# Channel mixing ahead of token pooling, and a new order of the first MLP products

### What does this kernel compute?

```python
def pool_mixer(h, w, scale):                    # windows 2, 4, 8, 16: one for each 256 channels
    cs = concatenate([zeros, cumsum(h, axis=1)], axis=1)
    for g, win in enumerate(POOL_WINDOWS):
        lo, hi = maximum(t - win // 2, 0), minimum(t + win // 2, S)
        outs.append((cs[hi] - cs[lo]) / (hi - lo) - h)          # of the group's channels
    d = stack(outs, axis=2)
    return einsum('bsgc,gce->bsge', d, w).reshape(B, S, D) * scale

x = x + pool_mixer(rms_norm(x, norm_mix_g), pool_w, pool_scale)
a = relu(rms_norm(x, norm_mlp_g) @ w_up)
x = x + (a * a) @ w_down
return rms_norm(x, final_norm_g)
```

### Which lines change?

Tokens are no longer loaded as row tiles. `x_turned` carries the halos (352 columns), and its windows are loaded alternately with `pool_w`. The mixer's gain is multiplied into `pool_w`; x is multiplied by it first, in fp32 for windows 0 and 1 and as three fp32r products of high and low parts for windows 2 and 3 (`mix`), which gives tokens on the partitions. Squares are taken in the turned layout, added on VectorE and summed over partitions by TensorE (`sum_squares`). The norm then scales the mixed rows on their way out of PSUM (`scale_mixed`), and a fp32 matmul with the unscaled band pools them (`pool_out`). Units 0 and 1 multiply all high parts of h2 first and its low parts last (`first_part`); unit 2 multiplies low weights last. Fifteen warm-up matmuls become nine. The diff, cut to its core; of the lines taken out most are left to the listing above:

```diff
 PARTS = tuple(n // CORES for n in SEQS)
+COLS = T + 4 * HALO
...
+WHOLE = WINDOWS // 2
+SUMS_AT = 400
...
-WARM_UP = 15
+WARM_UP = 9
...
+            first_band = room("first_band", [P, WINDOWS, OUT])
...
+            pw_full = room("pw_full", [P, WHOLE, CT, WC])
+            pw_hi = room("pw_hi", [P, WINDOWS - WHOLE, CT, WC], f32r)
+            pw_lo = room("pw_lo", [P, WINDOWS - WHOLE, CT, WC], f32r)
+            x_hi = room("x_hi", [P, WINDOWS - WHOLE, CT, COLS], f32r)
+            x_lo = room("x_lo", [P, WINDOWS - WHOLE, CT, COLS], f32r)
+            squares = room("squares", [P, WINDOWS, CT, COLS])
...
+            mixed = rooms.enter_context(nc.sbuf_tensor("mixed", [P, TILES, D], f32))
...
+            xt = rooms.enter_context(nc.sbuf_tensor("xt", [P, DT, COLS], f32))
...
+        def tokens(i):
+            return slice(i * OUT, i * OUT + P)
+        def mixed_bank(w, i):
+            return ps[:, 2 + w // 2 * TILES + i, w % 2 * WC:(w % 2 + 1) * WC]
+        def mixed_pair(pair, i):
+            return ps[:, 2 + pair * TILES + i, :]
+        def pair_rows(pair, i):
+            return mixed[:, i, pair * 2 * WC:(pair + 1) * 2 * WC]
...
+        sums_x = ps[:, 0, SUMS_AT:SUMS_AT + TILES]
...
+        ACT_SCALES = ((0, 2), (0,))
+        DVE_SCALES = ((1,), (1, 2))
...
-            load_rows(0)
+            for w in range(WINDOWS):
+                load_turned(w)
+                load_pool_w(w)
             sp.dma_start(edges[:, :, :], edge_bands).then_inc(edges_in, 16)
-            load_rows(1)
-            load_rows(2)
-            load_pool_w(0)
-            load_pool_w(1)
-            load_turned(0)
             load_w(0)
-            load_pool_w(2)
-            load_turned(1)
-            load_pool_w(3)
-            load_turned(2)
             load_w(1)
-            load_turned(3)
             for u in range(2, RAW):
                 load_w(u)
...
+            def square_x(w, cols):
+                nc.scalar.activation(squares[:, w, cols, :], xt[:, w * CT:(w + 1) * CT, :][:, cols, :], ACT.Square,
+                                     scale=D ** -0.5).then_inc(x_squared_act, 1)
+            def gain_pool_w(w):
+                act.wait_ge(pw_in[w], 16)
+                if w < WHOLE:
+                    nc.scalar.activation(pw_full[:, w, 0, :], pw_raw[:, w, 0, :], ACT.Copy,
+                                         scale=g_mix[:, w * CT:w * CT + 1]).then_inc(pw_act, 1)
+                else:
+                    for c in range(CT):
+                        nc.scalar.activation(pw_hi[:, w - WHOLE, c, :], pw_raw[:, w, c, :], ACT.Copy,
+                                             scale=g_mix[:, w * CT + c:w * CT + c + 1]).then_inc(pw_act, 1)
+            def split_x(w):
+                nc.scalar.copy(x_hi[:, w - WHOLE, :, :], xt[:, w * CT:(w + 1) * CT, :]).then_inc(x_hi_done, 1)
+            def scale_mixed(pair):
+                act.wait_ge(rs_x_done, 1)
+                for i in ACT_SCALES[pair]:
+                    act.wait_ge(mixed_done, (2 * pair + 1) * TILES + i + 1)
+                    nc.scalar.activation(pair_rows(pair, i), mixed_pair(pair, i), ACT.Copy,
+                                         scale=rs_x[:, i:i + 1]).then_inc(scaled_act, 1)
...
+            act.dma_start(gain[:, :, :], gains).then_inc(gain_in, 16)
             act.wait_ge(const_set, CONSTS)
             nc.scalar.activation(warm[:, :], ones[:, 0:1], ACT.Square)
...
+            both = slice(0, CT)
+            act.wait_ge(xt_in[0], 16)
+            square_x(0, both)
             act.wait_ge(gain_in, 16)
+            gain_pool_w(0)
+            act.wait_ge(xt_in[1], 16)
+            square_x(1, both)
+            gain_pool_w(1)
+            act.wait_ge(xt_in[2], 16)
+            split_x(2)
+            gain_pool_w(2)
+            square_x(2, both)
+            act.wait_ge(xt_in[3], 16)
+            square_x(3, slice(0, 1))
+            split_x(3)
+            gain_pool_w(3)
+            scale_mixed(0)
+            scale_mixed(1)
             split_w(0)
             split_h2(0)
             split_h2(1)
+            split_h2(2)
             split_w(1)
-            split_h2(2)
             split_h2(3)
             split_w(2)
...
+            def gain_pool_w(w):
+                dve.wait_ge(pw_in[w], 16)
+                if w < WHOLE:
+                    nc.vector.tensor_scalar(pw_full[:, w, 1, :], pw_raw[:, w, 1, :], g_mix[:, w * CT + 1:w * CT + 2],
+                                            None, ALU.mult).then_inc(pw_dve, 1)
+                else:
+                    for c in range(CT):
+                        dve.wait_ge(pw_act, WHOLE + (w - WHOLE) * CT + c + 1)
+                        nc.vector.scalar_tensor_tensor(pw_lo[:, w - WHOLE, c, :], pw_raw[:, w, c, :],
+                                                       g_mix[:, w * CT + c:w * CT + c + 1],
+                                                       pw_hi[:, w - WHOLE, c, :].bitcast(f32),
+                                                       ALU.mult, ALU.subtract).then_inc(pw_dve, 1)
+            def split_x(w):
+                dve.wait_ge(x_hi_done, w - WHOLE + 1)
+                nc.vector.tensor_tensor(x_lo[:, w - WHOLE, :, :], xt[:, w * CT:(w + 1) * CT, :],
+                                        x_hi[:, w - WHOLE, :, :].bitcast(f32), ALU.subtract).then_inc(x_lo_done, 1)
+            def scale_mixed(pair):
+                dve.wait_ge(rs_x_done, 1)
+                for i in DVE_SCALES[pair]:
+                    dve.wait_ge(mixed_done, (2 * pair + 1) * TILES + i + 1)
+                    nc.vector.tensor_scalar(pair_rows(pair, i), mixed_pair(pair, i), rs_x[:, i:i + 1], None,
+                                            ALU.mult).then_inc(scaled_dve, 1)
+            def add_squares(out, a, b, n):
+                if n > 1:
+                    dve.wait_ge(x_added, n - 1)
+                nc.vector.tensor_tensor(out, a, b, ALU.add).then_inc(x_added, 1)
             def add_pooled(w, es=range(CT)):
                 dve.wait_ge(xt_in[w], 16)
                 for d in (w * CT + e for e in es):
                     dve.wait_ge(pooled, d + 1)
+                    nc.vector.scalar_tensor_tensor(x1[:, d, :], mixer_bank(d), scale[:, d:d + 1],
+                                                   xt[:, d, HALO:HALO + T],
                                                    ALU.mult, ALU.add).then_inc(x1_done, 1)
...
             nc.vector.tensor_tensor(first_band[:, :, EDGE:], in_window[:, :, EDGE:],
                                     own_row[:, EDGE:].unsqueeze(1).to_broadcast([P, WINDOWS, OUT - EDGE]),
                                     ALU.subtract).then_inc(first_band_done, 1)
             dve.wait_ge(gain_in, 16)
+            gain_pool_w(0)
+            gain_pool_w(1)
+            dve.wait_ge(x_squared_act, 2)
+            add_squares(squares[:, 0, :, :], squares[:, 0, :, :], squares[:, 1, :, :], 1)
+            split_x(2)
+            gain_pool_w(2)
+            dve.wait_ge(x_squared_act, 3)
+            add_squares(squares[:, 0, :, :], squares[:, 0, :, :], squares[:, 2, :, :], 2)
+            add_squares(squares[:, 0, 0, :], squares[:, 0, 0, :], squares[:, 0, 1, :], 3)
+            dve.wait_ge(xt_in[3], 16)
+            nc.vector.scalar_tensor_tensor(squares[:, 3, 1, :], xt[:, DT - 1, :], 1.0 / D, xt[:, DT - 1, :],
+                                           ALU.mult, ALU.mult).then_inc(x_squared_dve, 1)
+            dve.wait_ge(x_squared_act, 4)
+            dve.wait_ge(x_squared_dve, 1)
+            add_squares(squares[:, 3, 0, :], squares[:, 3, 0, :], squares[:, 3, 1, :], 4)
+            add_squares(squares[:, 0, 0, :], squares[:, 0, 0, :], squares[:, 3, 0, :], 5)
+            split_x(3)
+            gain_pool_w(3)
+            dve.wait_ge(x_summed, TILES)
+            nc.vector.tensor_scalar(me_x[:, :], sums_x, EPS, None, ALU.add).then_inc(me_x_done, 1)
+            scale_mixed(0)
+            scale_mixed(1)
+            add_pooled(0)
+            add_pooled(1)
+            split_w(0)
+            add_pooled(2)
+            add_pooled(3)
+            split_w(1)
             for w in range(WINDOWS):
-            split_h2(0)
-            split_h2(1)
...
+            nc.gpsimd.tensor_copy(last_band[:, :, END + EDGE:END + PARTS[1] - EDGE],
+                                  inner[:, :, END + EDGE:END + PARTS[1] - EDGE]).then_inc(last_band_made, 1)
+            pool.wait_ge(me_x_done, 1)
+            nc.gpsimd.tensor_tensor(rs_x[:, :], me_x[:, :], power[:, :], ALU.pow).then_inc(rs_x_done, 1)
+            pool.wait_ge(edges_in, 16)
+            nc.gpsimd.tensor_copy(first_band[:, :, 0:EDGE], edges[:, :, 0:EDGE]).then_inc(first_band_done, 1)
...
+            def first_part(u, w, kind):
+                dst = unit_bank(u)
+                if kind == "high by low":
+                    pe.wait_ge(h2_lo_done, CT * (w + 1))
+                else:
+                    pe.wait_ge(h2_hi_done, CT * (w + 1))
```

(171 more changed lines are left out.)

98 lines of the change are left out of this document (4 added, 94 removed).

### What does the profiler show before the change?

The page is one execution under the profiler, slowest core; times in us unless marked ns, Lnnn a source line. Parts: engine busy times, 40 slices in busy tenths (PEclk is TensorE's granted clock), DMA queues, the critical chain, the costliest instruction groups (busy, mean ns, idle before and its releaser), DMA issues.

```text
span 260.0 us, 4060 instructions; the slowest of 8 cores (257.5 to 260.0 us)
## 1 busy us (share of the span) xinstructions
PE 250.8 (96%) x1666; PEld 246.8 (95%) x1666; DVE 134.6 (52%) x201; ACT 124.4 (48%) x202; POOL 4.6 (2%) x15
## 2 busy tenths in 40 slices
PE   8599999999999999999999999999999999999992
PEld 8587999999999999999999999999999999999981
DVE  5359936338677766655556543243535343534014
ACT  3265785545777765666655334342334343323110
POOL 2200000000000000000000000000000000000011
PEclk9979999999999999999999999999999999999996
DMA  7999496433544434454544344444444453300005
GB/s 165 295 308 318 124 262 210 156 124 130 158 163 162 146 127 147 147 164 161 161 124 138 147 163 161 164 146 133 136 153 161 163 158 124 127 0 0 3 0 202
DMA packets 11970, 39.20 MB, mean 151 GB/s; under 512 B 1456, under 2 KB 1712, under 8 KB 11952
## 3 DMA queue, kind: packets, MB, share of 16 engines
q1 hardware_dynamic: 11664, 38.43, 46.2%
q10 hardware_dynamic: 288, 0.52, 0.5%
HBM read 37.63 MB, written 1.31 MB: 150 GB/s over the span
## 4 chain that ended last, share of the span: by engine, by line
PE 93%; DMA 3%; DVE 1%; issue 1%; ACT 0%; SPq 0%; DVEq 0%; POOL 0%
PE ps L618 29%; PE ps L620 29%; PE ps L619 29%; PE ps L631 3%; DMA x_rows<-x_tiles 3%; PE ps L647 2%; DVE result L570 1%; ACT junk L315 0%; PE ps L682 0%; DVEq L82 0%; POOL rs_x L578 0%; PE ps L675 0%; PE ps L680 0%; SPq L278 0%; PE ps L689 0%
## 5 line engine op out<-in xcount | busy, mean ns | idle before, releaser
L413 DVE TENSOR_TENSOR w_lo<-w_raw,w_hi 128x1024 fp32r<-128x1024 f32 x64 | 78.1, 1225 | 97.0 <-ACT w_hi L309 97.0
L309 ACT CAST w_hi<-w_raw 128x1024 fp32r<-128x1024 f32 x64 | 66.8, 1045 | 91.2 <-PE ps L620 91.1
L618 PE MATMUL ps<-h_hi,w_hi 128*128 128x320 f32 x256 | 79.7, 311 | 0.0
L620 PE MATMUL ps<-a_hi,w_lo 128*128 128x320 f32 x256 | 79.2, 309 | 0.0
L618 PE MATMUL ps<-a_hi,w_hi 128*128 128x320 f32 x256 | 79.2, 309 | 0.0
L619 PE MATMUL ps<-a_lo,w_hi 128*128 128x320 f32 x256 | 79.2, 309 | 0.0
L620 PE MATMUL ps<-h_hi,w_lo 128*128 128x320 f32 x256 | 79.1, 309 | 0.0
L619 PE MATMUL ps<-h_lo,w_hi 128*128 128x320 f32 x256 | 79.1, 309 | 0.0
L618 PEld LDWEIGHTS ps<-h_hi,w_hi 128*128 128x128 f32 x256 | 48.1, 188 | 0.4 <-issue 0.2
L619 PEld LDWEIGHTS ps<-h_lo,w_hi 128*128 128x128 f32 x256 | 48.1, 188 | 0.2
L618 PEld LDWEIGHTS ps<-a_hi,w_hi 128*128 128x128 f32 x256 | 48.1, 188 | 0.0
(11 more groups left out here) (65 smaller groups left out, 96.1 us busy)
## 6 DMA issues: line engine op xcount, KB each, us to landing
w_raw<-weights SPq DMA_DIRECT2D x64, 512.0 KB, 3.3
x_rows<-x_tiles SPq DMA_DIRECT2D x3, 512.0 KB, 7.7
xt<-x_turned SPq DMA_DIRECT2D x4, 320.0 KB, 10.5
pw_raw<-pool_w SPq DMA_DIRECT2D x4, 256.0 KB, 9.4
out<-result SPq DMA_DIRECT2D x3, 256.0 KB, 2.2
out<-result ACTq DMA_DIRECT2D x2, 256.0 KB, 2.3
edges<-edge_bands SPq DMA_DIRECT2D x1, 64.0 KB, 3.3
ident<-ident_in SPq DMA_DIRECT2D x1, 64.0 KB, 14.9
```

What stands on the lines that cost most here:

```text
L309: nc.scalar.copy(w_hi[:, u % SPLIT, :, :], w_raw[:, u % RAW, :, :]).then_inc(w_hi_done, 1)
L413: nc.vector.tensor_tensor(w_lo[:, u % SPLIT, :, :], w_raw[:, u % RAW, :, :], w_hi[:, u % SPLIT, :, :].bitcast(f32), ALU.subtract).then_inc ...
L618: nc.tensor.matmul(dst, hi, b_hi, start=(opens and j == 0), stop=False)
L620: last = nc.tensor.matmul(dst, lo, b_hi, start=False, stop=(ends and j == DT - 1))
```

### How fast was the old version?

| what | before |
|---|---|
| time, median of 2 runs | 262.56 us |
| the profiled execution's own time, slowest core | 261.85 us |
| span of the profiled core (core 4) | 260.0 us |
| spans of the eight cores | 257.5 to 260.0 us |
| busy: TensorE, VectorE, ScalarE, GpSimd | 250.8, 134.6, 124.4, 4.6 us |
| chain that ended last: L618, L619, L620 (MLP products) | 29%, 29%, 29% |
| chain: L631 (pool_out), x_rows loads, L647 (banding) | 3%, 3%, 2% |
| DMA moved | 39.20 MB |

### What was predicted before the run?

TensorE was taken as the bound, with about 225.7 us of MLP matmuls unchanged; the head would close unit 1 at 30.3 to 32.5 us against 32.6, gaining 0.1 to 2.3 us. Forecast 260.9 us, range 258.4 to 263.0 us.

### Did it help?

Change in run time: +0.98%.

| what | before | after |
|---|---|---|
| time, median | 261.83 us (12 runs) | 264.77 us (13 runs) |
| ratio | | 1.0098, 95% interval 1.0071 to 1.0125 |
| span of the profiled, slowest core | 260.0 us (core 4) | 262.7 us (core 7) |
| last norm ready, that core | 13.10 us | 19.25 us |
| unit 1 closes, that core | 33.0 us | 35.8 us |

The kernel became about 1% slower.

What follows compares the result with a forecast made beforehand.

Steps and rivals of the forecast that it cites:

- Only the head, up to the end of the second MLP unit, can move: Before the MLP and its units 0 and 1: only this part changes; before the change unit 1 ends near 32.6 us.
- All of x and pool_w in between 11.5 and 13.5 us: Head loads: the 2.5 MB of x_turned and pool_w that mixing needs land between 11.5 and 13.5 us.
- three mixes in the shadow of the loads: Mixer in the head: three of the four mixes hide behind loads.
- The last mix (window 3's product with pool_w) ends at 16.5 to 18.3 us: Mixer in the head: the last mix waits for its splits on ScalarE and VectorE, ending at 16.5 to 18.3 us.
- Norm scaling follows the mix at once: Between last mix and pooling: norm scaling comes next, with no wait for the norm and no time of its own.
- TensorE through pooling at 23 to 25 us: End of the mixer: norm scaling and 24 pooling matmuls, 5.5 to 8 us, bring TensorE to 23 to 25 us.
- VectorE's 11.2 us of x1 sums, weight splits and low parts: VectorE behind the scaling: eight x1 sums, two weight splits, eight low parts, 11.2 us, until 29.7 to 31.5 us.
- With the low parts of h2 multiplied last, TensorE works through that chain: MLP units 0 and 1: TensorE works during VectorE's chain, closing unit 1 at 30.3 to 32.5 us, gaining 0.1 to 2.3 us.
- The way to a slower time, loads landing together near 14 us: Head loads interleave: mixing bunches up at low clock, VectorE's chain starts about 3 us later, time about 264.5 us.
- the fear that it falls in the mixer: Mixer in the head: waits between mixes may lower the clock and give back part of the 0.1 to 2.3 us gain.

### Why was the prediction wrong?

The main cause: the change puts the norm between the two products of the mixer, and the sum of squares that it needs puts 3.0 us of VectorE work, four additions and one square, between the splits of windows 2 and 3. The norm is ready at 19.25 us instead of 13.10 us on the slowest core. With that work left out (a norm of two of the eight channel tiles) it was ready 2.1 us earlier (16.8 against 18.9 us, medians), the median span of the cores of clock 0.975 and over fell from 261.4 to 258.7 us, by 2.2 us among cores of like clock (0.988 and over), and an execution with all cores so took 261.28 us, against 261.68 us for the kernel before. Among cores of like clock 0.7 of the 2.9 us between the two kernels are left, and no run takes them apart. What follows the norm did get shorter: to the end of the second MLP unit it is 16.5 us instead of 19.9 us. Later by 6.15 us and shorter by 3.4 us makes 2.75 us, and the span grew by 2.7 us.

- Only the head, up to the end of the second MLP unit, can move: right. From the second unit's end to the end of the span it was 226.8 to 227.2 us on every core of both kernels. On the slowest core that unit ended at 35.8 us, against 33.0 us before (not 32.6 us).
- All of x and pool_w in between 11.5 and 13.5 us, three mixes in the shadow of the loads: nearly right. On the slowest core window 2's pool_w was in at 11.97 us and window 3's, the last, at 13.7 us, on the eight cores at 13.6 to 14.9 us. Two mixes were over by then; the third ran from 13.6 to 15.9 us. It matters little: with the MLP's weight loads held back, the last of x and pool_w was in at 12.5 to 13.4 us, and the median span moved by only 0.25 us.
- The last mix (window 3's product with pool_w) ends at 16.5 to 18.3 us: this is the step that failed. It ended at 21.7 us on the slowest core and at 20.3 to 20.9 us on the four cores whose clock did not fall. The prediction counted splits and mixing, and gave the sum of squares no term, although the diff puts five additions into VectorE's queue, four of them and a square of its own ahead of window 3's split. These ran from 13.58 to 16.6 us, the split and the low weights until 18.25 us. With 3.0 us for them the stated 16.5 to 18.3 us become 19.5 to 21.3 us. On the slowest core the mix, at a lower clock, also took 3.4 us instead of 2.4.
- Norm scaling follows the mix at once: pooling did begin as the last mix ended, but only because the mix was as late as the norm. With window 3 split ahead of the later additions, the mix was over at 17.1 us, and TensorE idled 2.0 us for the norm and its scaling; the median span was 262.5 us, against 261.4 us without that reorder. The norm is a second path to pooling, as long as the first, and the prediction did not time it.
- TensorE through pooling at 23 to 25 us: it was 27.4 us. The 24 pooling products took 5.7 us, inside the 5.5 to 8 us stated; only their start was late.
- VectorE's 11.2 us of x1 sums, weight splits and low parts: right in size (23.06 to 34.09 us is 11.0 us, of them 0.8 us waits), wrong in place; it was to end at 29.7 to 31.5 us.
- With the low parts of h2 multiplied last, TensorE works through that chain: right in sign, and worth 1.7 us as built, as the old order of products, VectorE and ScalarE on the changed mixer had a median span of 263.1 us. But the new order brought a wait that the prediction did not see. ScalarE casts the second unit's weights behind window 2's high parts, and TensorE waited for it in the first twelve products. With that cast moved ahead the median span was 259.75 us, among cores of like clock 1.2 us less; the trace shows 0.9 us of it as time lost between the 48 products of the first two units.
- The way to a slower time, loads landing together near 14 us, was priced at 264.5 us, near the measured 264.77 us. The last load did land near 14 us, but that agreement is luck: landing it about 1 us earlier took 0.25 us off the median span, 0.5 us among cores of like clock.
- The clock: the fear that it falls in the mixer came true on four of eight cores. Those on which it fell around the last mix ended the second unit at 35.3 to 35.8 us, the others at 33.8 to 34.3 us. That the waits lowered it is not shown: from 11.5 to 14 us TensorE was busy for 1.92 us on core 7, whose clock fell, and for 1.24 us on core 1, whose clock stayed at 1.00. The kernel before has the same two groups (32.5 to 33.0 and 30.5 to 31.4 us), three of eight cores in the first, and within either group the change costs 2.8 to 2.9 us, so the clock explains little of the difference between the two kernels.

### What carries over to other kernels?

When a norm moves from the front of a chain to its middle, list everything that the norm needs, engine by engine, from the last landing on, and compare it with the other path into the same product: it is the later of the two that counts, and a reorder that shortened one alone gave nothing here. A reduction that was one accumulating instruction per tile can become a chain of full-width additions in another layout; give each its own term. When products are reordered so that one operand comes last, look at the queue that makes the first operand for what now stands ahead of it.

### What did the runs show of the hardware?

With four additions of squares moved from VectorE to GpSimd, VectorE's instructions beside them became slower. Window 3's low part, 0.88 us alone, took 1.64 us, and the pair of low weights, 0.88 us alone, took 2.24 us. A 128x352 square took 0.52 to 0.53 us on the six cores where it started before GpSimd's first addition, and 1.37 and 2.03 us on the two where it started after. GpSimd itself needed 3.45 and 1.99 us for additions that VectorE did in 1.45 and 1.08 us; how long it takes with VectorE idle no run shows. The work moved to an idle engine made the engine it left slower.

The Trainium skill says in SBUF — State Buffer, section Who interferes with whom, that a VectorE instruction with two SBUF inputs contends with a GpSimd instruction that reads SBUF. The trace agrees: the slowed VectorE operations have two such inputs, and went from 0.88 to 1.64 us and from 0.88 to 2.24 us.
